# The delta-rule branch's projections, convolution and gates spread over the attention loop and the triangular solve

**Profile.** The page is one execution under the profiler, slowest core; times in us unless marked ns, Lnnn a source line. Parts: engine busy times, 40 slices in busy tenths (PEclk is TensorE's granted clock), DMA queues, the critical chain, the costliest instruction groups (busy, mean ns, idle before and its releaser), DMA issues.

```text
span 1737.3 us, 24366 instructions
## 1 busy us (share of the span) xinstructions
PE 1549.4 (89%) x8882; PEld 754.7 (43%) x8882; DVE 598.0 (34%) x1319; ACT 237.4 (14%) x493; POOL 124.2 (7%) x243
## 2 busy tenths in 40 slices
PE   5989788988876786989999999999999999999997
PEld 3846444656656664833333333333233333233333
DVE  2169565133746434223222222221222222122223
ACT  2101333010410002021101010100101010010102
POOL 4300143233000001000000000000000000000000
PEclk9999899989877985989999999999999999999999
DMA  7624233446320001199999999999999999999994
GB/s 258 234 98 153 88 106 108 145 128 148 144 97 2 2 29 31 49 366 418 420 416 418 417 418 419 415 419 416 419 416 418 417 417 419 416 419 416 419 417 180
DMA packets 110280, 483.64 MB, mean 278 GB/s; under 512 B 15013, under 2 KB 16653, under 8 KB 77448
## 3 DMA queue, kind: packets, MB, share of 16 engines
q1 hardware_dynamic: 97744, 450.58, 64.6%
q0 software_dynamic: 11072, 30.65, 6.0%
q10 hardware_dynamic: 1408, 1.66, 0.3%
HBM read 478.86 MB, written 4.08 MB: 278 GB/s over the span
## 4 chain that ended last, share of the span: by engine, by line
PE 48%; DMA 20%; SPq 14%; DVE 10%; issue 3%; ACT 3%; POOLq 1%; POOL 0%; DVEq 0%; ACTq 0%
PE bank L868 44%; DMA arena<-in_w_gate_up_dram 18%; SPq L459 7%; SPq L448 6%; PE bank L871 5%; DMA arena<-in_w_down_dram 2%; DVE arena L1655 1%; DVE top L1654 1%; SPq L452 1%; ACT arena L704 1%; POOLq L566 1%; DMA arena<-in_cache_v_dram 1%; ACT arena L726 0%; DVE arena L1704 0%; DVE arena L1647 0%
## 5 line engine op out<-in xcount | busy, mean ns | idle before, releaser
L868 PE MATMUL bank<-arena 128*64 128x512 f32 (+9 forms) x7638 | 1388.4, 460 | 98.9 <-DMA arena<-in_w_gate_up_dram 25.0
L868 PEld LDWEIGHTS bank<-arena 128*64 128x64 f32 (+5 forms) x7638 | 632.3, 157 | 760.9 <-issue 480.4
L2105 DVE TENSOR_TENSOR arena<-arena,bank 128x528 f32<-128x528 f32 x132 | 84.1, 700 | 337.8 <-PE bank L868 337.8
L871 PE MATMUL bank<-ident,arena 128*128 128x128 f32 (+6 forms) x824 | 143.2, 300 | 61.0 <-DVE arena L1704 20.8
L871 PEld LDWEIGHTS bank<-ident,arena 128*128 128x128 f32 (+6 forms) x824 | 94.6, 148 | 180.0 <-issue 97.7
L823 ACT ACTIVATE arena<-bank 128x512 f32<-128x512 f32 x33 | 19.7, 598 | 599.9 <-PE bank L868 599.9
L2091 DVE TENSOR_SCALAR arena<-bank 128x512 f32<-128x512 f32 x32 | 22.1, 692 | 198.7 <-PE bank L868 198.7
L2086 DVE COPY arena<-bank 128x264 f32<-128x264 f32 x32 | 13.9, 433 | 162.3 <-PE bank L871 162.3
L840 ACT ACTIVATE arena<-bank 128x512 f32<-128x512 f32 x32 | 19.2, 599 | 208.0 <-PE bank L868 208.0
L567 POOL DMA_DIRECT2D arena<-in_cache_v_dram x64 | 34.5, 539 | 71.1 <-issue 71.1
L567 POOL DMA_DIRECT2D arena<-in_cache_k_dram x64 | 34.5, 539 | 53.1 <-issue 52.5
(11 more groups left out here) (316 smaller groups left out, 628.9 us busy)
## 6 DMA issues: line engine op xcount, KB each, us to landing
arena<-in_w_gate_up_dram SPq DMA_DIRECT2D x256, 1024.0 KB, 20.4
arena<-in_w_down_dram SPq DMA_DIRECT2D x128, 1024.0 KB, 24.8
arena<-in_w_in_dram SPq DMA_DIRECT2D x12, 2048.0 KB, 10.3
arena<-in_cache_k_dram POOLq DMA_DIRECT2D x64, 128.0 KB, 2.3
arena<-in_cache_v_dram POOLq DMA_DIRECT2D x64, 128.0 KB, 2.4
arena<-in_cache_mem_k_dram POOLq DMA_DIRECT2D x8, 512.0 KB, 5.8
arena<-in_w_mem_kv_dram SPq DMA_DIRECT2D x2, 2048.0 KB, 15.8
arena<-in_w_branch_dram SPq DMA_DIRECT2D x2, 2048.0 KB, 9.2
```

The lines of the kernel that those rows point to most:

```text
L868: return pe.matmul(out, lhsT, rhs, start=start, stop=stop, **kw)
L871: return pe.transpose(out, in_, ident[0:m, 0:m])
L2105: ve.tensor_tensor(at, at, both(SPREAD_AT[c]), ALU.add).then_inc(S("y_added"), 1)
```

**Old kernel.**

| | before |
|---|---|
| median of 3 runs | 1740.53 us (1737.7 to 1743.01) |
| profiled execution's own time | 1738.91 us |
| its span | 1737.3 us |
| TensorE busy | 1549.4 us (89%) |
| VectorE busy | 598.0 us (34%) |
| ScalarE busy | 237.4 us (14%) |
| GpSimd busy | 124.2 us (7%) |
| DMA, mean over the span | 278 GB/s |
| mean granted TensorE clock | 0.950 |

**Task.**

```python
def gdn_branch(qkv, z, b, a, conv_state, ssm_state, ...):
    y, new_conv = causal_conv(qkv, conv_state, conv_w)      # 4 taps, then SiLU
    q, k, v = jnp.split(y, ...)
    q = l2_norm(heads(q)) * GDN_DK ** -0.5
    k = l2_norm(heads(k))
    beta = jax.nn.sigmoid(b)
    g = -jnp.exp(a_log) * jax.nn.softplus(a + dt_bias)
    o, S = gdn_chunked(...) or gdn_recurrent(...)           # prompt: triangular solve by chunks of 64
    return rms_norm(o, norm_w) * jax.nn.silu(z), new_conv, S

def merge_out(x, o_gdn, o_dsa, o_mem, gates, w_branch, w_out):
    br = jnp.einsum('nbtc,ncd->nbtd', jnp.stack([o_gdn, o_dsa, o_mem]), w_branch)
    gt = jax.nn.sigmoid(gates.reshape(B, T, N_BRANCH, D_MODEL))
    return x + jnp.einsum('btnd,nbtd->btd', gt, br) @ w_out
```

**Patch.** The twelve tiles of q, k and v of the delta rule are projected in the attention loop, half a tile a pass, between the sample's first step and the transposes of the probabilities. ScalarE multiplies each tile by the four convolution weights as it evacuates it, GpSimd adds the shifted products between its page loads, and SiLU is made with tanh in the same loop; the gates use tanh too. Pairs and quadruples of score matmuls of the sample write different partitions of one bank. The norms of q and k are taken on rows of 32 partitions, and applied during merge steps 0 to 7; the z tiles get their SiLU when they are projected. The sample's convolution is a few wide instructions. Merge steps 8 to 15 are cut into gate halves and branch parts and put between the steps of the delta rule. In the solve, GpSimd makes the level masks and ScalarE copies the first products. The early rounds of the top 256 go from 17 to 15, so five are left behind the loop instead of three. The output norm of the delta rule uses one square root and one reciprocal.

```diff
-        EARLY_ROUNDS = 17
+        EARLY_ROUNDS = 15
...
+            def conv_taps(t):
+                pool.wait_ge(S("tap_evac"), 4 * t + 4)
+                for i in range(3):
+                    s = 3 - i
+                    ins = pool.tensor_tensor(conv[:, t, s:NP], conv[:, t, s:NP], taps[:, i, 0:NP - s], ALU.add)
+                    if i < 2:
+                        link(ins)
+                    else:
+                        ins.then_inc(S("taps_ready"), 1)
...
                         pool.dma_start(buf[:, j * 256:(j + 1) * 256],
                                        src[0, bass.DynSlice(page, 1)]
                                        .rearrange("o p h d -> (o p) (h d)")).then_inc(done, 16)
+                if 3 <= u < 15:
+                    conv_taps(u - 3)
...
+            for l in range(6):
+                for a in range(2):
+                    pool.wait_ge(*after("kk_read", a + 1))
+                    if l >= 2:
+                        pool.wait_ge(S("T1_ps"), 2 * (l - 2) + a + 1)
+                    if l == 2:
+                        pool.wait_ge(S("XT_ready"), a + 1)
+                    pool.tensor_tensor(Lm[l % 2][:, a, :].rearrange("p (h c) -> p h c", h=8), MT[:, a, :].rearrange("p (h c) -> p h c", h=8),
+                                       level[:, l * 64:(l + 1) * 64].unsqueeze(1).to_broadcast([P, 8, 64]), ALU.mult)\
+                        .then_inc(S("lvl_ready"), 1)
...
+            def conv_evac(t):
+                act.wait_ge(S("proj_done"), QKV0 + t + 1)
+                if t:
+                    act.wait_ge(S("taps_ready"), t)
+                for i in (3, 0, 1, 2):
+                    act.activation(conv[:, t, :] if i == 3 else taps[:, i, :], bank[7][:, 0:NT], ACT.Copy,
+                                   scale=svT[:, 16 + i * 12 + t:17 + i * 12 + t]).then_inc(S("tap_evac"), 1)
+                act.activation(rawtail[:, t, :], bank[7][:, NP - 3:NT], ACT.Copy).then_inc(S("proj_evac"), 1)
+            def conv_tanh(t):
+                act.wait_ge(S("taps_ready"), t + 1)
+                if t >= 2:
+                    act.wait_ge(S("silu_ready"), t - 1)
+                act.activation(ctan[t % 2], conv[:, t, 0:NP], ACT.Tanh).then_inc(S("ctanh_ready"), 1)
...
             for i in range(len(heads_it)):
+                if i >= 2 and i % 2 == 0:
+                    conv_evac(i // 2 - 1)
                 keys_out(2 * i)
                 exp_it(i)
                 if i >= 1:
                     out_it(i - 1)
                 keys_out(2 * i + 1)
+                if i >= 4 and i % 2 == 0:
+                    conv_tanh(i // 2 - 2)
...
+            def T1_out(l):
+                for a in range(2):
+                    act.wait_ge(S("T1_ps"), 2 * l + a + 1)
+                    if l > 1:
+                        act.wait_ge(S("T2_ps"), 2 * (l - 2) + a + 1)
+                    signal(act.activation(T1[:, a, :], bank[4 + a][:, :], ACT.Copy), "T1_ready")
...
+            def project_half(t, half):
+                nm, c, m, dst = tiles[QKV0 + t]
+                if half == 0:
+                    if t % 4 == 0:
+                        wait_piece(pe, nm)
+                    if t:
+                        pe.wait_ge(S("tap_evac"), 4 * t)
+                        pe.wait_ge(S("proj_evac"), QKV0 + t)
+                w = piece_view(nm)
+                for k in range(4 * half, 4 * half + 4):
+                    last = mm(bank[7][:, 0:NT], w[:, k, c:c + P], hT[:, k, :], k == 0, k == KD - 1)
+                if half:
+                    last.then_inc(S("proj_done"), 1)
...
+                gate_half(i, 0)
+                gate_half(i, 1)
+            def branch(i):
...
-            def mem_scores(m):
-                pe.wait_ge(*after("smk_ready", m + 1))
-                for j in range(2):
-                    h = 2 * (m % 2) + j
-                    r = (m // 2) * 4 + h
-                    last = mm(bank[3][0:32, 0:256], Qm[:, r, :], ktbuf[m % 3][:, j * 256:(j + 1) * 256],
-                              r == 0, r == 31)
...
+            def mem_scores(b):
+                pe.wait_ge(*after("smk_ready", 2 * b + 2))
+                for h in range(4):
+                    last = mm(bank[3][32 * h:32 * h + 32, 0:256], Qm[:, 4 * b + h, :],
+                              ktbuf[(2 * b + h // 2) % 3][:, (h % 2) * 256:(h % 2) * 256 + 256], b == 0, b == NS - 1)
                 last.then_inc(S("smk_used"), 1)
-            def key_scores(m):
-                b, t, hf = m // 4, (m // 2) % 2, m % 2
-                pe.wait_ge(*after("sk_ready", m + 1))
-                if m == 0:
+            def key_scores(n):
+                pe.wait_ge(*after("sk_ready", 2 * n + 2))
+                if n == 0:
                     pe.wait_ge(S("sm_read"), 1)
-                mm(bank[3 + 4 * hf][0:64, :], QdT[:, b * 2 + t, :], ktbuf[(16 + m) % 3], m < 2, False).then_inc(S("sk_used"), 1)
+                for hf in range(2):
+                    mm(bank[3][hf * 64:hf * 64 + 64, :], QdT[:, n, :], ktbuf[(16 + 2 * n + hf) % 3], n == 0, False)
...
                 if i + 1 < len(heads_it):
                     scores(i + 1)
                 sample_step(2 * i)
+                project_half(i // 2, i % 2)
                 nk = width(heads_it[i]) // P
                 pe.wait_ge(S("att_p"), i + 1)
...
+            mem_values(2)
+            mem_values(3)
+            for g in range(2):
+                for t in range(4):
+                    pe.wait_ge(S("qksq_ready"), 4 * g + t + 1)
+                    last = mm(bank[6 + g][32 * t:32 * t + 32, 0:NT], blockones[:, 48:80], sqt[4 * g + t])
+                last.then_inc(S("ssq_ps"), 1)
...
+            def norm_row(t):
+                if t == 0:
+                    pe.wait_ge(*after("nrec_ready", 1))
+                else:
+                    pe.wait_ge(S("nrow_read"), t)
+                rows = slice(32 * (t % 4), 32 * (t % 4) + 32)
+                mm(bank[5][:, 0:NT], headrow[rows, :], nrec[rows, t // 4, :]).then_inc(S("nrow_ps"), 1)
...
-            for i in range(8, 12):
-                merge(i)
-            pe.wait_ge(*after("crow_ready", 1))
-            pe.wait_ge(S("merge_step"), 12)
-            for t in range(8):
-                pe.wait_ge(*after("qksq_ready", t + 1))
-                if t >= 4:
-                    pe.wait_ge(*after("qkroot_ready", t - 3))
-                mm(bank[t % 4][:, 0:NT], blockones[:, :], nrm[:, t, :]).then_inc(S("qksum_ps"), 1)
-            for i in range(12, 16):
-                merge(i)
-            pe.wait_ge(S("merge_step"), 16)
...
+            gate_half(8, 0)
+            pe.wait_ge(*after("crow_ready", 1))
             pe.wait_ge(*after("bg_ready", 2))
             mm(bank[5][:, 0:16], cumul[:, :], gcols[:, :])
             mm(bank[5][:, 16:32], blockones[:, :], gcols[:, :]).then_inc(S("G_ps"), 1)
+            gate_half(8, 1)
             pe.wait_ge(*after("G_ready", 1))
             for a in range(2):
                 last = tr(bank[6][0:8, a * P:(a + 1) * P], Gcols[:, 8 * a:8 * a + 8], P)
             last.then_inc(S("GT_ps"), 1)
+            branch(8)
             pe.wait_ge(*after("GT_ready", 1))
-            for hp in range(4):
-                if hp >= 2:
-                    pe.wait_ge(*after("EG_ready", hp - 1))
-                mm(bank[4 + hp % 2][:, 0:NT], headsel[0:8, hp * P:(hp + 1) * P], proj[0:8, AA, :]).then_inc(S("EG_ps"), 1)
+            for hp in range(2):
+                mm(bank[4 + hp][:, 0:NT], headsel[0:8, hp * P:(hp + 1) * P], proj[0:8, AA, :]).then_inc(S("EG_first"), 1)
             for hp in range(4):
                 last = mm(bank[7][:, hp * 8:hp * 8 + 8], headsel[0:8, hp * P:(hp + 1) * P], proj[0:8, BE, NP:NT])
...
+            gate_half(9, 0)
+            for hp in range(2, 4):
+                pe.wait_ge(*after("EG_ready", hp - 1))
+                mm(bank[2 + hp][:, 0:NT], headsel[0:8, hp * P:(hp + 1) * P], proj[0:8, AA, :]).then_inc(S("EG_last"), 1)
+            gate_half(9, 1)
+            def row(r):
+                pe.wait_ge(S("diag_ready"), r + 1)
+                if r:
+                    pe.wait_ge(S("row_read"), r)
+                mm(bank[6][:, :], blockones[:, :], dg).then_inc(S("row_ps"), 1)
+            row(0)
+            branch(9)
+            row(1)
+            gate_half(10, 0)
+            row(2)
+            gate_half(10, 1)
+            row(3)
+            branch(10)
+            merge_gate(11)
...
+            first_product(0)
+            branch(12)
+            first_product(1)
+            gate_half(13, 0)
+            second_product(1)
+            gate_half(13, 1)
+            first_product(2)
+            branch(13)
+            second_product(2)
+            gate_half(14, 0)
+            first_product(3)
+            gate_half(14, 1)
+            second_product(3)
+            branch(14)
+            first_product(4)
+            gate_half(15, 0)
+            second_product(4)
+            gate_half(15, 1)
+            first_product(5)
```

(129 more changed lines are left out.)

408 lines of the change are left out of this document (234 added, 174 removed).

**Effect.** Run time went down by 4.0%.

The changed kernel takes 1670.62 us, the median of four runs (1670.24 to 1671.56), against 1741.15 us (1737.7 to 1743.01) for the kernel before on the same chip. The ratio is 0.9598, with a 95% interval from 0.9581 to 0.9615. That is 70.5 us less where 54 us were forecast, and inside the range. The profiled execution has a span of 1668.6 us.

A forecast was written before the change was run, and what follows sets the result against it. Experts start when the output projection is done and stream steadily, so time saved ahead of them, in TensorE's fixed order, counts fully: 51 + 5 + 6 - 8 = 54 us saved, about 1686 us, range 1664 to 1710.

The forecast's parts named there:

- the experts' part only starts earlier, and takes as long: Behind the output projection: experts stream weights at a steady rate, so time saved ahead comes off the end one for one.
- the merge steps, convolution and norms ahead of the decays leave: Between convolution rows and decays: the change empties a 66 us stretch; 15 us charged back in the delta rule, 51 saved.
- the step that sized it: Merge steps 8 to 15: 96 matmuls, 21.38 us, go into the delta rule's idle 33 of 100 us; 15 us don't fit.
- 5 us ahead of the attention loop: Ahead of the attention loop: VectorE's top-value rounds end last; two leave at about 2.5 us each, 5 us saved.
- the loop pays 8 us: Attention loop: GpSimd's page loads plus added taps, guessed at 2.5 us a tile, keep ScalarE waiting; 8 us charged.
- The forecast's sum of TensorE's work in the loop: Attention loop: 96 projection matmuls add 21 us, against 20.8 us of waits for the probabilities and some score matmul overlap.
- nothing gained behind the loop: Behind the attention loop: four v tiles leave, paid back by two more rounds and decay functions ahead of sample's scores; zero.
- 6 us for the cheaper output norm: Output norm of the delta rule: the cheaper form saves 6 us.
- way to a slower kernel: Attention loop: GpSimd adds of 6 us a tile, twelve pairs lose some 70 us, 1750 us; chance of slower 0.04.

**Why the prediction was right in direction and range, and where its terms missed.**

The main cause of the measured gain is the stretch from the convolution rows to the end of the delta rule's solve: 157.1 us before, 105.3 us after, 51.7 of the 68.7 us between the two profiled spans. Two parts make it.

- *Merge steps in the gaps, 20 us.* With merge steps 8 to 15 put in a row again the stretch took 125.9 us and the kernel 1690.3 instead of 1670.6 us.
- *Work that left or moved, 31 us.* This is what remains of the gain with the steps in a row. In that kernel the part up to the first product of decays (the matmul that spreads a row of decays over the partitions) took 53.5 us, where the kernel before took 70.2 us. The trace before shows 16.0 us there that are gone: a wait of 7.5 us for the sample's convolution and ScalarE's functions, 6.5 us of norm products and half of the 3.9 us of row transposes. From that product to the end of the solve 86.8 us became 72.4 us. Of these 14.4 us, 10.6 us lie in four levels of the solve, 36.6 us before and 26.0 us in that kernel. At each level TensorE waited 2.1 us for VectorE's level mask before, and 0.65 us, for a subtraction, in that kernel, where GpSimd makes the masks; that is 5.8 us of the four levels. The other 4.8 us are busy time: the 192 records of a level took 7.4 us in three levels and 5.9 us in one before, and 5.8 us in that kernel. That moving the masks and copies did it is read from the traces; no run gave them back with the steps in a row.

What the moved masks and copies are worth with the merge steps in the gaps was run: given back to VectorE there, they cost 3.2 us of the kernel's time and 6.5 us of the stretch.

Point by point:

- *The forecast that the experts' part only starts earlier, and takes as long.* Right: from branch parts 16 to 23 to the end it took 1050.4 us before and 1051.0 us after.
- *The forecast that the merge steps, convolution and norms ahead of the decays leave, 66 us, and 15 us come back in the delta rule: 51 us.* The total is right to a microsecond, by luck in part, since the step that sized it is not. Up to the first product of decays 54.8 us left, and only 3.1 us came back behind it. The forecast took 96 records for the 96 matmuls of eight merge steps. Each matmul leaves two records, so they were four steps; the eight are 192 records and took 42.9 us in a row. More work went into the gaps than was charged. It fitted because the gaps were not only idle time: TensorE's granted clock was 0.80 over the stretch before and 0.75 in its second half, means of its two levels, 1.2 and 2.4 GHz, and 0.98 over the stretch after. A two-record product of 512 columns went from 2.05 to 1.12 us. With the merge steps in a row the clock behind them was 0.74 again and that product took 2.08 us. TensorE's waits between these products were 1.7 to 2.3 us before and are at most 0.45 us after. The Trainium skill, TensorE: Matmul & The Clock Gate, section Part 1: The HAM clock gate, states that the default state is throttled and activity releases it; by these rows the trace agrees. Of the 20.6 us that putting the steps in a row added to the stretch, 7.9 us are busy time of the same 1474 matmul records, and the rest is idle time.
- *The forecast of 5 us ahead of the attention loop, from two rounds of the top 256 that leave.* The mechanism is right, and a second one was overlooked. The start moved by 14.6 us. Two rounds are 5.1 us of it. Projecting the queries ahead of the index scores again gave 5.8 us of it back, and 5.5 us of the kernel's time. The remaining 3.7 us are of the size of one projection tile (16 records, 3.6 us), and the indexer has one tile fewer; this was not run. Both are in the full change, and in none of the lines shown above: the tiles of q and k left room behind the index scores, the query tiles took it, and so VectorE's rounds began earlier.
- *The forecast that the loop pays 8 us, for GpSimd's adds.* It paid 11.5 us, mostly for the reason given: with the adds left out the loop took 130.2 instead of 138.6 us. The adds take 2.24 us a tile, against the guess of 2.5 us. The 11 us that the forecast read for the eight page loads of two passes were too much, since the 87.6 us behind them hold 9.8 us of waiting ahead of the first load and pauses between the sets. In the changed kernel, back to back, eight loads take 9.0 us, and with the adds 11.3 us for two passes is GpSimd's pace. The 8 us were a charge without a sum; by the forecast's own 11 and 2.5 us GpSimd's pace would have been 13.5 us. The forecast's sum of TensorE's work in the loop was mis-sized by the same count of records: the tiles add 50.5 us of busy time, not 21 us. What took it in were the 20.8 us of waits that vanished and 29.4 us that the sample's score matmuls saved, since two or four of them now write different partitions of one bank and run at the same time, together 50.2 us. TensorE's new waits in the loop, 7.7 us for ScalarE's copies of the tiles, behind GpSimd's adds, are gone in the run without the adds.
- *The forecast of nothing gained behind the loop, where four tiles of v leave and two rounds come.* It was 10.7 us less, and 2.0 us of it came back in the next stretch, which now applies the norms of q and k. The four tiles are 64 records, 14.4 us at 0.225 us each, twice what the forecast's count of records gives. The payback was real: TensorE waits 7.4 us for VectorE's mask of the sample's scores there, behind four table loads of ScalarE at 1.28 us each.
- *The forecast of 6 us for the cheaper output norm of the delta rule.* Right in size: the stretch that holds it lost 5.7 us. The wait of TensorE in front of the last branch parts fell from 11.2 to 2.1 us, and the way from the first transposes of the residual to those parts from 23.0 to 15.4 us, 7.7 us. The chunk scan and the sample's state ahead of it took 74.7 us instead of 72.7 us; with other parts of the kernel edited they took 73.1 to 74.4 us, so part of this is no effect of the change.
- *The forecast's way to a slower kernel: adds of 6 us a tile on GpSimd, and every pair of passes waiting for them.* It names the right engine. The adds took 2.24 us, and the loop's loss stayed at 11.5 us.

The place of the half tile of projections in each pass is a cause of its own. Put behind the transposes of the probabilities and the sample's second step, it left TensorE waiting 27.8 us for the probabilities and cost 9.8 us. And the loop was the right host: with all twelve tiles in a row ahead of it the kernel was 50.6 us slower than with them inside (the adds left out in both), because the tiles cost 45.6 us there and the loop without them took 131.8 us instead of 130.2 us.

**What to carry to other kernels.**

A loop whose matmul engine waits a little at each pass can take in more work than its idle time suggests, since in this case filler also held the clock: put the filler right in front of the wait, and price it against both the idle time and the stretch's granted clock. Before a row's count is used as a number of matmuls, divide a known group by its count in the code; here that factor of two went through three terms, the merge steps, the loop's tiles and the tiles of v, and its effect on the sum stayed small only by luck. And when work leaves a place, look for what moves into the room it leaves, and for the engine that now sets the loop's pace: here GpSimd, with page loads and adds back to back.

**What the runs showed of the hardware.**

The same level mask of 128x512 took 685 ns on VectorE before and 1298 ns on GpSimd after, 1.9 times. It still paid together with ScalarE's copies, as giving both back to VectorE made the stretch 6.5 us longer. The Trainium skill, GPSIMD Engine Reference, section 4.1 Engine selection, gives about 2 times for work with two inputs; the trace agrees.

```profile
L1901 DVE TENSOR_TENSOR arena<-arena,level 128x512 f32<-128x512 f32 x12 | 7.7, 685 | 0.1
```

```profile
L628 POOL TENSOR_TENSOR arena<-arena,level 128x512 f32<-128x512 f32 x12 | 15.3, 1298 | 55.3 <-DVE arena L2081 35.2 <-PE bank L971 13.8 <-DVE arena L2107 6.2
```

Unexpected was how much the loop's clock depends on its filler. Without the twelve tiles TensorE was busy for 98.5 of 131.8 us, at a granted clock of 0.83, and with them for 125.4 of 130.2 us, at 0.98. The 490 records that both loops have took 98.5 us of busy time without the tiles and 75.1 us with them (125.4 us less the 50.3 us of the tiles). With TensorE's idle time down from 33.3 to 4.8 us as well, the loop with 192 records more was 1.6 us shorter.
